# More projection blocks as seven-product pairs, in a hybrid encoder layer on one Trainium2 core

## The diff under test

- Blocks 6 to 11 become three pairs (EARLY), run by a new loop on TensorE. Their results go into the padded conv input (split_columns, fourth_columns, other_columns). The two blocks of mq and the two of the short conv's h become pairs 3 and 4; the four older pairs follow as 5 to 8, the gate pairs as 9 to 15.
- GpSimd's token sums no longer wait for the last conv; its weight sums start right behind. Early weight sums lie in the memory tokens' place, so the load of the cached values moves behind pair 3 on SP.
- The two L2 norms and the output norm take the logarithm and an exponential of -0.5 times it, on ScalarE, instead of add, root and reciprocal.
- At the changeover to the gate pairs the first pair's banks and waits are changed, the last plain merge stands between the last two heads' updates, and the third output norm's products follow the first gate pair.
- At the start the token tiles and the first weights load in smaller pieces. At the tail the last down product precedes a scatter, and GpSimd multiplies the first columns by the final norm's weight.

```diff
+        wsum_first = lay("wsum_first", [P, 2, 4, 512], over="ring", skip=4 * 4096)
...
-        PJ_MEM, PJ_WAB, PJ_MQ, PJ_SC, PJ = (12, 14), 13, 15, 17, 19
-        MID = 4
+        WHOLE = 6
+        PJ_MEM, PJ_WAB, PJ = (WHOLE, WHOLE + 2), WHOLE + 1, WHOLE + 3
+        EARLY, MID = 3, 9
...
-        PAIR_AT = [(5, 0), (5, 2), (6, 0), (6, 2)]
+        PAIR_AT = [(1, 2), (2, 0), (2, 2), (4, 2), (4, 0), (5, 0), (5, 2), (6, 0), (6, 2)]
...
-            return (0, 4, 5) if p >= MID and (p - MID) % 2 else (1, 2, 3)
+            return (2 - p % 2, 3, 0) if p < EARLY else (1, 2, 3) if p < MID else (0, 4, 5) if (p - MID) % 2 else (3, 1, 2)
+            return (wsum_first if p <= EARLY else wsum_mid if p < MID else wsum)[:, p % 2, i, :]
...
+        XT_PART = (0, 1, 2, 2, 3, 3, 4, 4)
...
+            sp_.wait_ge(S["zp"], 7 * (EARLY + 1))
+            dma(vc, A["cache_mem_v"][0].rearrange("s (m p) h d -> p s m (h d)", p=P)).then_inc(S["vc_in"], 16)
...
+            for q in range(RAW, WHOLE):
                 columns_of(q, q // 4, q % 4)
...
+            for e in range(EARLY):
+                if e < 2:
+                    pe.wait_ge(S["pjev"], 3 + 3 * e)
+                else:
+                    pe.wait_ge(S["s1e"], 2 * (e - 1))
+                product_1(e)
+                if e:
+                    pe.wait_ge(S["ue"], 5 * e)
+                else:
+                    pe.wait_ge(S["pjev"], 5)
+                product_6(e)
+                product_5(e)
+                product_7(e)
+                product_2(e)
+                product_3(e)
+                product_4(e)
+                if e == 0:
+                    pe.wait_ge(S["vec_in"], 32)
+                    norm_sums(0)
+
+            pe.wait_ge(S["ue"], 5 * EARLY - 1)
+            pe.wait_ge(S["s1e"], 2 * EARLY)
...
+            pe.wait_ge(S["co"], 1)
+            prompt_keys_turned()
+            branch_pair_begun(4)
+            branch_pair_opened(4)
+            product_7(4)
+            pe.wait_ge(S["nroot"], 3)
+            pe.wait_ge(S["pT"], 1)
+            pe.wait_ge(S["s1e"], 8)
+            pe.wait_ge(S["ue"], 20)
+            scores(0)
+            product_2(4)
+            product_3(4)
+            product_4(4)
+            branch_pair_begun(5)
+            prob_turned(0)
+            branch_pair_opened(5)
+            values(0)
+            scores(1)
+            branch_pair_closed(5)
+            prob_turned(1)
+            branch_pair_begun(6)
...
-                    pe.wait_ge(S["gsig"], PLAIN)
+                    pe.wait_ge(S["mrg"], PLAIN - 1)
...
-                if g < 2:
-                    pe.wait_ge(S["mrg"], PLAIN)
-                else:
+                if g == 0:
+                    pe.wait_ge(S["gsig"], PLAIN)
+                elif g >= 2:
                     pe.wait_ge(S["ue"], 5 * (p - 1))
                 if g == 1:
                     pe.wait_ge(S["st_upd"], 8)
                 product_6(p)
+                if g == 0:
+                    pe.wait_ge(S["mrg"], PLAIN)
...
+            pe.wait_ge(loaded[5], 16 * (TRUNK_SLOT.count(5) + 1))
+            down_last(1, 1).then_inc(S["used"], 1)
             pe.wait_ge(S["ylo"], E)
             last_scatter(0)
-            pe.wait_ge(loaded[5], 16 * (TRUNK_SLOT.count(5) + 1))
-            down_last(1, 1).then_inc(S["used"], 1)
...
-                act.wait_ge(S["nadd"], g + 1)
-                f(nr4[:, :, :], nr4[:, :, :], ACT.Sqrt).then_inc(S["nsqrt"], 1)
+                act.wait_ge(S["nsum"], g + 1)
+                if g:
+                    act.wait_ge(S["norm"], g)
+                for k in range(2):
+                    sums = bank(4 + 2 * k, 2).rearrange("p (c n) -> p c n", c=2)
+                    last = f(nr4[:, 2 * k:2 * k + 2, :], sums[:, :, 0:TOK], ACT.Ln, bias=small[:, 62:63])
+                last.then_inc(S["nroot"], 1)
+                act.wait_ge(S["nroot"], 2 * g + 1)
+                f(nr4[:, :, :], nr4[:, :, :], ACT.Exp, scale=-0.5).then_inc(S["nroot"], 1)
+
+            def first_product(p):
+
+                act.wait_ge(S["zp"], 7 * p + 1)
+                if p:
+                    act.wait_ge(S["ue"], 5 * p)
+                f(part[:, 0, :], bank(pair_banks(p)[0])[:, 0:HT], ACT.Copy).then_inc(S["s1e"], 1)
+
+            def first_quarter(p, dst, kind):
+
+                act.wait_ge(S["zp"], 7 * p + 5)
+                f(dst, bank(pair_banks(p)[0])[:, 0:HT], kind).then_inc(S["s1e"], 1)
 
...
+            for c in range(RAW, WHOLE):
                 evacuate(c)
                 silu(c - 1)
                 if c == 4:
                     squares(0)
-                elif c == 8:
+            for e in range(EARLY):
+                c = WHOLE + 2 * e
+                first_product(e)
+                silu(c - 1)
+                if e == 1:
                     act.wait_ge(S["nsum"], 1)
                     squares(1)
-                    norm_root(0)
+                first_quarter(e, xp[:, c, 3:3 + HT], ACT.Copy)
+                silu(c)
             silu(NQKV - 1)
-
             act.wait_ge(S["abp"], 2)
             f(ab4, bank(0)[:, 0:TOK], ACT.Copy).then_inc(S["abp"], 1)
+            norm_root(0)
             evacuate(PJ_MEM[0])
...
+                act.wait_ge(S["osum"], t + 1)
+                f(osq, bank((4, 5, 4)[t]).rearrange("p (h n) -> p h n", h=4), ACT.Ln, scale=1.0 / P, bias=small[:, 62:63])\
+                    .then_inc(S["onorm"], 1)
                 act.wait_ge(S["onorm"], t + 1)
-                f(osq, osq, ACT.Sqrt).then_inc(S["osqrt"], 1)
+                f(osq, osq, ACT.Exp, scale=-0.5).then_inc(S["osqrt"], 1)
...
+            def split_columns(c, a, b):
+
+                v.tensor_tensor(xp[:, c, 3 + HT:LP], a[:, 0:256 - HT], b[:, 0:256 - HT], ALU.add)
+                return v.tensor_tensor(xp[:, c, LP:WP].rearrange("p (s k) -> p s k", k=3 + LS)[:, :, 3:3 + LS],
+                                       a[:, 256 - HT:HT].rearrange("p (s k) -> p s k", k=LS),
+                                       b[:, 256 - HT:HT].rearrange("p (s k) -> p s k", k=LS), ALU.add)
+
+
+            def fourth_columns(e):
+
+                z2, z3 = (bank(b)[:, 0:HT] for b in pair_banks(e)[1:])
+                s1, u3 = part[:, 0, :], part[:, 2, :]
+                dve.wait_ge(S["zp"], 7 * e + 4)
+                v.tensor_tensor(u3, z2, s1, ALU.add).then_inc(S["ue"], 1)
+                dve.wait_ge(S["ue"], 5 * e + 2)
+                split_columns(WHOLE + 2 * e + 1, z3, u3).then_inc(S["ue"], 1)
+
+            def other_columns(e):
+
+                z2, z3 = (bank(b)[:, 0:HT] for b in pair_banks(e)[1:])
+                s1, u2 = part[:, 0, :], part[:, 1, :]
+                dve.wait_ge(S["zp"], 7 * e + 6)
+                split_columns(WHOLE + 2 * e, z3, u2).then_inc(S["ue"], 1)
+                dve.wait_ge(S["zp"], 7 * e + 7)
+                v.tensor_tensor(xp[:, WHOLE + 2 * e + 1, 3:3 + HT], z2, s1, ALU.add).then_inc(S["ue"], 1)
+
+            for c in range(RAW, WHOLE - 1):
                 conv(c)
             dve.wait_ge(S["vec_in"], 32)
             v.tensor_copy(ones_r, ones)
             squares_low(0)
-            for c in range(6, 8):
-                conv(c)
-            norm_add(0)
-            for c in range(8, 11):
-                conv(c)
+            for e in range(EARLY):
+                c = WHOLE + 2 * e
+                second_sum(e)
+                conv(c - 1)
+                fourth_columns(e)
+                other_columns(e)
+                if c + 2 < NQKV:
+                    conv(c)
+            conv(10)
             v.tensor_tensor(mT, mT, norms[:, 16:24].unsqueeze(2).to_broadcast([P, KT8, 2 * P]), ALU.mult).then_inc(S["xv"], 1)
             squares_low(1)
...
+            second_sum(3)
+            fourth_quarter(3, mq)
+            other_quarters(3, mq)
+            norm_scale(1)
+            second_sum(4)
+            fourth_quarter(4, hT)
             scores_max(0)
+            other_quarters(4, hT)
             scores_scaled(0)
             link(v.memset(qm[:, :], 0.0))
...
-            def output_norm(t, b):
-
-                dve.wait_ge(S["osum"], t + 1)
-                v.tensor_scalar(osq, bv4(b), 1.0 / P, EPS, ALU.mult, ALU.add).then_inc(S["onorm"], 1)
+            def output_norm(t):
+
                 dve.wait_ge(S["osqrt"], t + 1)
-                link(v.reciprocal(osq, osq))
                 link(v.scalar_tensor_tensor(out=oS, in0=oS, scalar=norms[:, 24:25], in1=osq, op0=ALU.mult, op1=ALU.mult))
...
-                if hh == 1:
-                    output_norm(2, 4)
-                merges_of("sp", hh)
+                if hh == 2:
+                    merges(ALL_UNITS)
+                else:
+                    merges_of("sp", hh)
...
+                if g == 0:
+                    output_norm(2)
...
-            pool.wait_ge(S["co"], 1)
             pool.wait_ge(S["xv"], KT8 // 2 + KT8)
             pool.wait_ge(S["pj"], RAW)
...
-            pool.wait_ge(S["pj"], PJ_MQ)
-            pool.wait_ge(S["nsum"], 2)
```

(77 more changed lines are left out.)

348 lines of the change are left out of this document (127 added, 221 removed).

## What the kernel has to compute

```python
def trunk_layer(x, ...):
    xn = rmsnorm(x, p['norm1_w'])
    proj = xn @ p['w_in']
    (q, k, v, a_logit, b_logit, dn_gate, sc_b, sc_c, sc_h, mq, g_dn, g_sc, g_mem) = split_in(proj)
    qkv, _ = causal_conv(concat([q, k, v]), dn_conv_buf, p['dn_conv_w'])
    q, k, v = split(silu(qkv))
    q = l2norm(q) * DN_HEAD_DIM ** -0.5;  k = l2norm(k)
    o, state = gated_delta_chunked(q, k, v, g, beta, dn_state)
    o = o * rsqrt(mean(o * o) + EPS) * p['dn_norm_w'] * silu(dn_gate)
    y_sc = sc_b * causal_conv(sc_c * sc_h, ...)
    y_mem = mem_attend(mq, mk, mv)
    merged = sigmoid(g_dn) * (o @ w_br0) + sigmoid(g_sc) * (y_sc @ w_br1) + sigmoid(g_mem) * (y_mem @ w_br2)
    h = x + merged @ p['w_o']
    return h + moe(rmsnorm(h, p['norm2_w']), ...)   # top 4 of 32 experts
```

## The kernel as it stood

| what | us |
|---|---|
| median of 3 runs (1379.23 to 1382.23) | 1379.79 |
| the profiled execution | 1381.94 |
| its span, first to last instruction | 1380.1 |
| PE busy in the span | 1321.1 (96%) |
| DVE, ACT, POOL busy | 491.9, 234.4, 65.3 |

### Profiler output for the unedited kernel

How to read it: one execution, slowest core, us unless ns; L and a number is a source line. 1 busy time by engine, 2 the same in 40 slices (tenths; PEclk the granted TensorE clock), 3 DMA queues, 4 the chain that set the end, 5 groups by cost and what they waited for, 6 DMA issues and landing times.

```text
span 1380.1 us, 17081 instructions
## 1 busy us (share of the span) xinstructions
PE 1321.1 (96%) x7445; PEld 698.6 (51%) x7445; DVE 491.9 (36%) x934; ACT 234.4 (17%) x465; POOL 65.3 (5%) x52
## 2 busy tenths in 40 slices
PE   9999999979999999999999998999999989899896
PEld 5658967749865443443443434434344343434432
DVE  4684553373223333323232232322313322232233
ACT  4533231221101211110110111101111010101112
POOL 0041100034300000000000000000000000000000
PEclk9999999999999999999999999999999999999999
DMA  9631611102855999999999999999999999999994
GB/s 383 230 137 62 191 7 63 62 1 74 304 231 215 367 429 427 434 431 431 432 425 436 426 431 434 427 433 430 427 436 429 428 430 429 432 434 427 426 426 195
DMA packets 46221, 457.86 MB, mean 332 GB/s; under 512 B 12288, under 2 KB 19968, under 8 KB 28096
## 3 DMA queue, kind: packets, MB, share of 16 engines
q1 hardware_dynamic: 46000, 456.48, 79.4%
q10 hardware_dynamic: 144, 0.26, 0.1%
HBM read 452.09 MB, written 4.64 MB: 331 GB/s over the span
## 4 chain that ended last, share of the span: by engine, by line
PE 69%; DMA 25%; DVE 4%; ACT 1%; issue 0%; ACTq 0%; DVEq 0%
PE ps L1289 31%; DMA sb_slots<-in_w_up_dram 17%; DMA sb_slots<-in_w_down_dram 7%; PE ps L803 7%; PE ps L665 6%; PE ps L1260 4%; PE ps L902 3%; PE ps L1169 3%; PE ps L919 3%; PE ps L638 2%; PE ps L1328 2%; PE ps L704 1%; DVE sb_h L2422 1%; DVE sb_ring L2242 1%; PE ps L1033 1%; PE ps L1351 1%
## 5 line engine op out<-in xcount | busy, mean ns | idle before, releaser
L1289 PE MATMUL ps<-sb_slots,sb_xg 128*64 128x512 f32 x2044 | 458.0, 601 | 20.3 <-DMA sb_slots<-in_w_up_dram 15.4
L1289 PEld LDWEIGHTS ps<-sb_slots,sb_xg 128*64 128x64 f32 x2044 | 142.3, 138 | 289.1 <-issue 259.2
L1289 PE MATMUL ps<-sb_slots,sb_hidT 128*64 128x512 f32 x992 | 219.1, 594 | 8.4 <-DMA sb_slots<-in_w_down_dram 8.4
L1289 PEld LDWEIGHTS ps<-sb_slots,sb_hidT 128*64 128x64 f32 x992 | 73.5, 137 | 141.0 <-issue 140.8
L2384 DVE TENSOR_TENSOR sb_hg<-ps,sb_biases 128x512 f32<-128x512 f32 x32 | 22.1, 691 | 293.6 <-PE ps L638 293.6
L2422 DVE TENSOR_TENSOR sb_h<-sb_h,ps 128x512 f32<-128x512 f32 x90 | 56.5, 683 | 100.5 <-PE ps L1328 100.4
L1260 PEld LDWEIGHTS ps<-sb_onehot,sb_xn 128*128 128x128 f32 x720 | 81.5, 192 | 12.2 <-issue 12.2
L1260 PE MATMUL ps<-sb_onehot,sb_xn 128*128 128x128 f32 x720 | 84.4, 277 | 0.0
L1787 ACT ACTIVATE sb_g_sb<-ps 128x512 f32<-128x512 f32 x32 | 19.1, 598 | 322.0 <-PE ps L1289 322.0
L665 PE MATMUL ps<-sb_xn,sb_ring 128*128 128x384 f32 x208 | 68.0, 486 | 0.0
L2351 DVE TENSOR_TENSOR sb_xg<-ps,sb_vec 128x512 f32<-128x512 f32 x16 | 11.1, 692 | 144.7 <-PE ps L1260 142.7
(11 more groups left out here) (378 smaller groups left out, 1340.0 us busy)
## 6 DMA issues: line engine op xcount, KB each, us to landing
sb_slots<-in_w_down_dram SPq DMA_DIRECT2D x26, 4096.0 KB, 31.5
sb_slots<-in_w_gate_dram SPq DMA_DIRECT2D x25, 4096.0 KB, 35.1
sb_slots<-in_w_up_dram SPq DMA_DIRECT2D x17, 4096.0 KB, 34.4
sb_slots<-in_w_up_dram SPq DMA_DIRECT2D x29, 2048.0 KB, 32.4
sb_slots<-in_w_gate_dram SPq DMA_DIRECT2D x13, 2048.0 KB, 14.9
sb_ring<-in_w_cols_dram SPq DMA_DIRECT2D x11, 2048.0 KB, 8.6
sb_slots<-in_w_down_dram SPq DMA_DIRECT2D x9, 2048.0 KB, 32.2
sb_slots<-in_w_down_dram SPq DMA_DIRECT2D x6, 1024.0 KB, 20.9
```

The lines of the kernel that those rows point to most:

```text
L1289: last = mm(o, x(k), columns(kind if kind != "up1" or k >= 4 else "up", w, i, j), start=(k == 0), stop=(k == KT8 - 1))
```

## Expected

Bound by TensorE's waits (69% of the chain), then the expert weight stream carrying the trunk's shift. Front +21.1, changeover -9.7, start -0.2, tail -0.3 sum to +10.9: 1391 us median, range 1384 to 1397.

## Measured

Slower: a run takes 1.2% more time than it did.

The changed kernel takes 1397.04 us, median of four runs, against 1380.37 us before: a ratio of 1.0120, 95% interval 1.0108 to 1.0132. The forecast was 1391 us with a range to 1397, slower; the time lies at the upper end of the range. The profiled execution has a span of 1395.7 us, 15.6 more than before.

The account below looks back on a forecast made before the run.

Parts of the forecast that it names:

- The mechanism: Early convs: each VectorE multiply-add waits out one GpSimd operation, then runs 0.5 us; front +18.8 us before clock; chance 0.60.
- The one without contention: Rival: convs keep 0.64 us a multiply-add beside GpSimd; front +2.1, total -8.1, 1372 us (1371 to 1375); chance 0.24.
- Half the contention: Rival: convs beside GpSimd suffer half the slowdown; front about +10 cancels the changeover, 1380 us; chance 0.12.
- the changeover did what it says: Denies the rival that the last merge still ends behind the state updates: front stays, 1400 us; chance 0.04.
- The waits: TensorE before product 6, product 7 of pairs 0 to 2, three fourth quarters (0.7 each), memory columns: 22.4 us.
- The clock: Early stage: lower clock after the 7.1 us wait costs 2.8, about 2.1 stays; 4.0 and 4.1 us waits cost nothing.
- the 3.6 saved: TensorE's saving from running blocks 6 to 11 as three early pairs, 1.2 us a pair.
- The two other pairs: Pairs 3 and 4: save 2.4 us, give back about 1.8 before turned probabilities and 0.8 before silu pairs' product 3.
- The changeover: Start of gate pairs: -10.2 us from waits of 1.35, 0.8, 5.3 and clock 2.8; -9.7 after moved norm products' 0.5.
- The ends: Start with smaller transfers: -0.2 us (0 to -0.5); tail with reordered down product and GpSimd multiplications: -0.3 (-0.6 to +0.5).
- The stream: Expert weight stream starts when the trunk frees its slots, so the trunk's shift carries to the kernel's end in full.
- the front: Everything up to the cumulative sums: +19.0 us at the upper bound of contention, +21 with clock, +2.1 without contention.

## Looking back

### Why the prediction was right, and where a term was mis-sized

- **The mechanism.** Right: where the two engines meet, VectorE and GpSimd alternate strictly. That conv 4 and the second sum of pair 0 came within 0.2 us of their forecast is partly luck. Not nearly all of the fifteen multiply-adds up to there met GpSimd, but those of convs 0, 2 and 3; they added 7.3 us. The other 5.0 came from operations that the prediction left at their length (the three scalings, a copy and a two-element operation), less 1.8 by an earlier start and an idle stretch that went.
- **The rivals.** The one without contention is out for the kernel as it stands. With the contention taken away (the convs in PSUM) the time was 1379.2, not its 1372. Its front, +2.1, isn't laid out in the prediction beyond the 4.0 us before the memory columns; measured was +6.2, with 2.9 us for the second sum and lower clock behind two waits. That is 4 of the 7 us; the rest isn't assigned. Half the contention is out by the same front (+10 against +25.8 below), and the changeover did what it says.
- **The waits.** Forecast 4.1, 7.1, 1.7, 3.3, 2.2 (three times 0.7) and 4.0, sum 22.4; measured 4.20, 5.22, 2.52, 3.91, 0.3 and 3.60, sum 19.7. Each is where it was named and for whom. The second sum came when forecast, but the two products ahead ran at the lower clock (4.55 us for 2.76), so TensorE came to it 1.8 us later and waited that much less; two of the three 0.7 vanished the same way. One wait, 0.39 us for VectorE before the last whole block, wasn't forecast.
- **The clock is the term that failed.** Forecast 2.1 us, taken once, with the waits of 4.1 and 4.0 us "taken at nothing". The stretch lost 27.6; less the waits (19.7) and plus the 3.6 saved that leaves 11.5 us. Four slow stretches carry most of it: 1.8 (products 6 and 5 of pair 0), 1.9 behind the 5.2 us wait, 2.6 behind the 3.9 (both against the same products with TensorE kept busy), and 3.0 in the memory columns (10.17 against 7.13); of the other 2 us, 0.7 lie in the three whole blocks in front (16.1 us from 23.14 to 39.26, with the wait of 0.39, against 15.4 for three at the old pace), and the rest isn't assigned. The waits of 3.60, 3.91, 4.20 and 5.22 us were each followed by the lower level. The bound was in the prediction (0 to 2.8 a time), but the value was taken at its lower end without a row nearer to 4 us than the 5.3 that lost the clock. For the wait before product 7 of pair 2 (forecast at 3.3 us) it had no clock term at all, so that the clock was lost three times more than forecast, not twice as in the upper end of its range.
- **The two other pairs.** Forecast -2.4 + 1.8 + 0.8 = +0.2, measured -1.83. The wait for the turned probabilities came (1.25, not 1.8), but the 0.8 before product 3 of the silu pairs was already in the kernel before (0.62 us there, 0.63 after), and a wait of 0.67 us for ScalarE's copy of the queries went.
- **The changeover.** Forecast -10.2, then +0.5 before product 7 of gate pair 1; measured -10.29 and a wait of 0.47. The total was right, its division not: as the run with the merge put back shows, the merge's place is worth 1.4 of the 5.3 us, and the clock held there.
- **The ends.** The start shows -1.36 in this profile, but the first product with normed tokens lies at 24.50 and 22.23 us in two traces with the old start and between 22.31 and 23.26 in ten with the new: not told apart. The tail came out at +0.66, beyond the range of -0.6 to +0.5. The prediction priced the product's move and left out that GpSimd's multiplications would hold up VectorE there, by the mechanism that it used for the convs.
- **The stream.** Carried in full: +0.09 us from the first expert product to the last down product.

By its own terms, then, the front was +25.8 (27.6 - 1.8) instead of +21.1, the changeover right, the tail 1.0 worse and the start 1.2 better, by a start that varies that much.

The Trainium skill, "SBUF — State Buffer", section "Who interferes with whom", also says that copy, cast and tensor_scalar can take the ports that VectorE shares with GpSimd. The traces agree: the conv's scaling took 0.99 to 1.35 us beside GpSimd against 0.43 alone, and the tail's three-element operation 1.26 against 0.16. The prediction had priced the scaling at 0.43 throughout.

### What to carry to other kernels

Work that is moved to an idle GpSimd wasn't free here while VectorE ran operations that live in SBUF alone (a multiply-add took 1.6 us instead of 0.64): look at giving such operations their sums in PSUM (0.65 us beside GpSimd), or put GpSimd's work elsewhere, before counting what the move saves. A gap on TensorE is to be priced with the clock behind it, and a repaired wait with what stands next in the other queues: here the scaling moved forward gave nothing that can be told from noise by itself, while with the copy on ScalarE moved too its wait and its successor were both gone.

### What the runs showed of the hardware

- A wait of 2.52 us before product 7 of pair 1 left the granted clock at 1.00 in the changed kernel, and was followed by 0.50 in the run with the scaling moved: the same length went both ways.
- A copy of 32 elements a partition on VectorE (L1971) took 1.81 us beside GpSimd's first token sum, which takes 1.83; the same copy took 0.18 us in the kernel before. Its length was that of the operation beside it.
- A logarithm and the exponential that follows it each had a table load of 1.28 us ahead of it in the norms read here (the run with the scaling moved), so that one of the two norms over 1536 elements holds ScalarE for 5.7 us (1.28 + 1.69 + 1.28 + 1.48).
